# Softmax sums of three step pairs in eight added up on GpSimd, in an encoder layer with attention and a recurrence

### Which function is being tuned?

```python
# D_MODEL 1024, 16 sequences of 2048, 8 query heads and 2 kv heads of 64, D_FF 2816
u = rms_norm(h, norm_mix)
q, k, v, xl, gl = split(u @ w_in)                      # 512 | 128 | 128 | 512 | 512
q, k = rope(rms_norm(q)), rope(rms_norm(k))
# attention, no mask
s = einsum('bkgqd,bksd->bkgqs', q, k) * 64 ** -0.5
p = softmax(s, axis=-1)
attn = einsum('bkgqs,bksd->bkgqd', p, v)
# recurrence, forward and backward, over a width-4 convolution of xl
lru = (scan_forward(conv(xl)) + scan_backward(conv(xl))) * gelu(gl)
h = h + concat(rms_norm(attn), rms_norm(lru)) @ w_out
u = rms_norm(h, norm_ffn)
h = h + (silu(u @ w_gate) * (u @ w_up)) @ w_down
```

### What does the change do?

In blocks 8 to 31 of 32, pairs 0, 2 and 4 of a block's eight no longer have their four sum matmuls. GpSimd adds the exponentials of these pairs into one f32 tile `p_sum` of 128x1024 (`add`, five operations a block), then writes it as a high and a low bf16 part (`split`, four operations on 512 columns); four matmuls with ones take the parts in at pair 7. The exponential that reuses a buffer waits for the addition as well, the last pair waits for the split, and the first addition of a block waits for the last pair of the block before. The second halves of the parts lie in `p_sum` itself. `osb` and `osm`, which `o` fills, have one buffer instead of two, and `o` waits for the store of the block before. The ring of down-projection weights has 3 and 6 buffers instead of 4 and 7 in its first two stages. The scheduler's costs, ranks, shifts and paces have new values, so that the order of items differs throughout the kernel; these number tables are left out but for the paces.

```diff
-RING_EARLY, RING_MID, RING_LATE = (6, 4, 2), (10, 7, 2), (16, 11, 4)
+ADDED = (0, 2, 4)
+ADD_FROM, ADD_TO = 8, 32
+RING_EARLY, RING_MID, RING_LATE = (6, 3, 2), (10, 6, 2), (16, 11, 4)
 MID, LATE = 4, 4
...
-RELEASE_EARLY = -0.4832
-PACE = 3.0213
-C1_AT = ((0, 8), (0, 21), (1, 20), (2, 21))
+RELEASE_EARLY = -0.7048
+PACE = 2.7857
+C1_AT = ((0, 8), (0, 20), (1, 18), (2, 21))
+
+
+def added(i):
+
+    return ADD_FROM <= i // 16 < ADD_TO and i % 16 // 2 in ADDED
+
+
+def adds_done(i):
+
+    m, pairs = i // 16 - ADD_FROM, ADDED.index(i % 16 // 2) + 1
+    return (2 * len(ADDED) - 1) * m + 2 * pairs - 1
 
...
     if kind == "exp":
         i = NSTEP * g + item[2]
-        return [score_of(i)] + ([("pv",) + divmod((i - NPB) | 1, NSTEP)] if i >= NPB else [])
+        j = (i - NPB) | 1
+        return [score_of(i)] + ([("pv",) + divmod(j, NSTEP)] if i >= NPB else []) + ([("add",) + divmod(j, NSTEP)] if added(j) else [])
+    if kind == "add":
+        i = NSTEP * g + item[2]
+        before = [("pv",) + divmod(i - 2, NSTEP)] if i % 16 == 1 else [("add", g, item[2] // 16 * 16 + 2 * ADDED[ADDED.index(i % 16 // 2) - 1] + 1)]
+        return [("exp",) + item[1:], ("st", 7, 5), ("st", 7, 13)] + before
+    if kind == "split":
+        return [("add", g, 16 * item[2] + 2 * ADDED[-1] + 1)]
     if kind == "pv":
         s, si = item[1:]
         n = 16 * s + si // 16
         free = [("o",) + divmod(n - 1, 16)] if si % 16 == 1 and n else []
         c = 4 * s + si % 16 // 4
+        if si % 16 == 15 and added(16 * n):
+            free = [("split", s, si // 16)]
         return [("exp", s, si), ("ev", c, 1)] + free
     if kind == "o":
         n = 16 * g + item[2]
-        return [("pv", g, 16 * item[2] + 15)] + ([("os",) + divmod(n - 2, 16)] if n > 1 else [])
+        return [("pv", g, 16 * item[2] + 15)] + ([("os",) + divmod(n - 1, 16)] if n else [])
     if kind == "os":
...
-PACE_FROM = 193
+PACE_FROM = 181
...
-        osb = [RB.alloc([128, 512], F32) for _ in range(2)]
-
-        osm = [RB.alloc([128, 512], F32) for _ in range(2)]
+        osb = RB.alloc([128, 512], F32)
+        osm = RB.alloc([128, 512], F32)
+        p_sum = RB.alloc([128, 1024], F32)
...
+        high, low = [RD.alloc([128, 512], BF16)], [RD.alloc([128, 512], BF16)]
+        high.append(p_sum.bitcast(BF16)[:, 0:512])
+        low.append(p_sum.bitcast(BF16)[:, 512:1024])
...
                     for e in range(2):
                         for f in range(4):
-                            mm(bank(4)[32 * f:32 * f + 32, :], lhsT=V[s][:, kc - 1 + e, 32 * f:32 * f + 32],
+                            ins = mm(bank(4)[32 * f:32 * f + 32, :], lhsT=V[s][:, kc - 1 + e, 32 * f:32 * f + 32],
                                rhs=Pb[(i - 1 + e) % NPB][:, 512 * (f // 2):512 * (f // 2) + 512], start=kc - 1 + e == 0,
                                stop=kc - 1 + e == 15)
-                    for e in range(2):
-                        for u in range(2):
-                            part = 64 * e + 32 * u
-                            ins = mm(bank(5)[part:part + 32, :], lhsT=ones_bf[:, 0:32],
-                                     rhs=Pb[(i - 1 + e) % NPB][:, 512 * u:512 * u + 512], start=kc == 1, stop=kc == 15)
+                    split = added(16 * n)
+                    if not added(i):
+                        for e in range(2):
+                            for u in range(2):
+                                part = 64 * e + 32 * u
+                                ins = mm(bank(5)[part:part + 32, :], lhsT=ones_bf[:, 0:32],
+                                         rhs=Pb[(i - 1 + e) % NPB][:, 512 * u:512 * u + 512],
+                                         start=kc == (3 if split else 1), stop=kc == 15 and not split)
+                    if split and kc == 15:
+                        q.wait_ge(p_split, 4 * (n - ADD_FROM + 1))
+                        for e in range(2):
+                            for u in range(2):
+                                part = 64 * e + 32 * u
+                                ins = mm(bank(5)[part:part + 32, :], lhsT=ones_bf[:, 0:32], rhs=(low if e else high)[u],
+                                         start=False, stop=True)
                     ins.then_inc(weighed, 2)
...
                     q.wait_ge(weighed, ((i - NPB) | 1) + 1)
+                    if added((i - NPB) | 1):
+                        q.wait_ge(p_added, adds_done((i - NPB) | 1))
                     q.wait_ge(scored, i + 1)
                     q.at(act(out=Pb[i % NPB], in_=bank(pair(i)[0], 1024), func=AF.Exp, scale=0.125)).then_inc(exped, 1)
...
                     n = 16 * s + blk
-                    q.wait_ge(osb_out[n % 2], 16 * (n // 2))
-                    q.wait_ge(sum_out[n % 2], 32 * (n // 2))
+                    if n:
+                        q.wait_ge(osb_out[(n - 1) % 2], 16 * ((n - 1) // 2 + 1))
+                        q.wait_ge(sum_out[(n - 1) % 2], 32 * ((n - 1) // 2 + 1))
                     q.wait_ge(weighed, 16 * n + 16)
-                    q.at(engine.tensor_copy(out=osb[n % 2], in_=bank(4))).then_inc(o_out, 1)
-                    engine.tensor_copy(out=osm[n % 2], in_=bank(5)).then_inc(o_out, 1)
+                    q.at(engine.tensor_copy(out=osb, in_=bank(4))).then_inc(o_out, 1)
+                    engine.tensor_copy(out=osm, in_=bank(5)).then_inc(o_out, 1)
...
+                elif kind == "add":
+                    s, si = item[1:]
+                    i, n = NSTEP * s + si, 16 * s + si // 16
+                    if i % 16 == 1:
+                        if n == ADD_FROM:
+                            mixer_space(q)
+                        else:
+                            q.wait_ge(weighed, 16 * n)
+                        q.wait_ge(p_split, 4 * (n - ADD_FROM))
+                    done = adds_done(i) - 2
+                    if i % 16 == 1:
+                        q.wait_ge(exped, i + 1)
+                        q.at(engine.tensor_tensor(out=p_sum, in0=Pb[(i - 1) % NPB], in1=Pb[i % NPB], op=ALU.add)).then_inc(p_added, 1)
+                    else:
+                        for e in range(2):
+                            q.wait_ge(exped, i + e)
+                            q.wait_ge(p_added, done + e)
+                            q.at(engine.tensor_tensor(out=p_sum, in0=p_sum, in1=Pb[(i - 1 + e) % NPB], op=ALU.add)).then_inc(p_added, 1)
+                elif kind == "split":
+                    s, blk = item[1:]
+                    m = 16 * s + blk - ADD_FROM
+                    q.wait_ge(p_added, (2 * len(ADDED) - 1) * (m + 1))
+                    for u in range(2):
+                        part = p_sum[:, 512 * u:512 * u + 512]
+                        q.wait_ge(p_split, 4 * m + 2 * u)
+                        q.at(engine.tensor_copy(out=high[u], in_=part)).then_inc(p_split, 1)
+                        q.wait_ge(p_split, 4 * m + 2 * u + 1)
+                        q.at(engine.tensor_tensor(out=low[u], in0=part, in1=high[u], op=ALU.subtract)).then_inc(p_split, 1)
...
-                    starts(q.at(engine.dma_start(out=at_d[s][qc, j], in_=osb[n % 2])), osb_out[n % 2])
+                    starts(q.at(engine.dma_start(out=at_d[s][qc, j], in_=osb)), osb_out[n % 2])
                     for e in range(2):
                         starts(engine.dma_start(out=sm_d[s][qc, e, j].rearrange("(u t) -> u t", u=2),
-                                                in_=osm[n % 2][64 * e:64 * e + 64:32, :]), sum_out[n % 2])
+                                                in_=osm[64 * e:64 * e + 64:32, :]), sum_out[n % 2])
```

More of the change, by code:

```diff
@@ L95 @@
 KINDS = {
[2 rows of a table removed]
[2 rows of a table added]
     "gu": ("PE", 1.75), "dn": ("PE", 2.4), "xsq": ("ACT", 0.708), "xr": ("ACT", 1.393), "ev": ("ACT", 0.6),
-    "qr": ("ACT", 1.35), "exp": ("ACT", 1.02), "tanh": ("ACT", 0.612), "decay": ("ACT", 1.1), "root": ("ACT", 1.1),
-    "mr": ("ACT", 1.35), "hr": ("ACT", 1.35), "hsq": ("ACT", 0.59), "gt": ("ACT", 0.6), "u": ("DVE", 0.72),
+    "qr": ("ACT", 1.35), "exp": ("ACT", 1.017), "tanh": ("ACT", 0.612), "decay": ("ACT", 1.1), "root": ("ACT", 1.1),
+    "mr": ("ACT", 1.35), "hr": ("ACT", 1.35), "hsq": ("ACT", 0.571), "gt": ("ACT", 0.6), "u": ("DVE", 0.72),
@@ L101 @@
     "qm": ("DVE", 1.428), "rot": ("DVE", 0.72), "o": ("DVE", 1.25), "sums": ("DVE", 0.294), "tap": ("DVE", 1.6),
     "gx": ("DVE", 1.6), "rx": ("DVE", 1.281), "scan": ("DVE", 2.45), "lro": ("DVE", 1.3), "att": ("DVE", 0.7),
-    "msq": ("DVE", 1.4), "mnm": ("DVE", 0.742), "ra": ("DVE", 0.71), "hadd": ("DVE", 0.7), "u2": ("DVE", 0.596),
-    "gs": ("DVE", 0.72), "ff": ("DVE", 0.72), "hd": ("DVE", 0.72), "st": ("POOL", 0.456), "tap0": ("POOL", 1.95),
+    "msq": ("DVE", 1.4), "mnm": ("DVE", 0.75), "ra": ("DVE", 0.71), "hadd": ("DVE", 0.642), "u2": ("DVE", 0.596),
@@ L105 @@
+    "gs": ("DVE", 0.72), "ff": ("DVE", 0.72), "hd": ("DVE", 0.759), "st": ("POOL", 0.456), "tap0": ("POOL", 1.95),
```

(23 more changed lines are left out.)

### What did one profiled run look like?

One profiled execution on the slowest core, in us unless ns is written; L12 is line 12 of the kernel. 1 busy time (PEld: TensorE's weight loads), 2 busy tenths in 40 slices (PEclk: granted clock), 3 DMA queues, 4 the chain that ended last, 5 costly groups with the idle time before them and its releaser, 6 DMA issues.

```text
span 1866.9 us, 38171 instructions; the slowest of 8 cores (1843.6 to 1866.9 us)
## 1 busy us (share of the span) xinstructions
PE 1706.5 (91%) x15314; PEld 706.0 (38%) x15314; DVE 959.0 (51%) x1237; ACT 1091.7 (58%) x1368; POOL 270.7 (15%) x295
## 2 busy tenths in 40 slices
PE   5999877856798989889999899999999999999998
PEld 2444322311233333333333334444444444444443
DVE  2555565765637476362263632576754565444231
ACT  3777997999677987987779767463221131131110
POOL 2223334452001112110011100130000000000000
PEclk9999978878899999999999999999999999999999
DMA  9786797998655455463443653577896675755622
GB/s 183 207 224 197 158 163 139 153 153 168 179 150 125 130 138 179 141 180 108 127 136 117 170 153 104 163 216 224 238 297 184 191 237 154 224 168 166 185 75 84
DMA packets 168809, 312.19 MB, mean 167 GB/s; under 512 B 32704, under 2 KB 45248, under 8 KB 168640
## 3 DMA queue, kind: packets, MB, share of 16 engines
q1 hardware_dynamic: 130832, 248.22, 47.3%
q0 software_dynamic: 37808, 61.54, 15.8%
HBM read 282.64 MB, written 70.12 MB: 189 GB/s over the span
## 4 chain that ended last, share of the span: by engine, by line
PE 69%; ACT 11%; DMA 10%; issue 4%; DVE 4%; SPq 1%; POOL 0%; POOLq 0%; DVEq 0%; ACTq 0%
PE ps_all L991 33%; PE ps_all L993 16%; PE ps_all L1022 7%; PE ps_all L1050 5%; ACT arena L1171 5%; PE ps_all L1066 4%; DMA arena<-gl_d 2%; DMA arena<-xT 2%; DMA arena<-rs_d 2%; PE ps_all L1072 2%; DMA lr_d<-arena 1%; ACT arena L1183 1%; DMA gl_d<-arena 1%; ACT L1171 1%; ACT L1195 1%
## 5 line engine op out<-in xcount | busy, mean ns | idle before, releaser
L991 PE MATMUL ps_all<-arena 128*128 128x512 bf16 x3050 | 661.1, 379 | 1.4 <-ACT arena L1124 0.7
L1171 ACT ACTIVATE arena<-ps_all 128x1024 bf16<-128x1024 f32 x512 | 499.1, 1030 | 98.9 <-PE ps_all L1050 97.1
L991 PEld LDWEIGHTS ps_all<-arena 128*128 128x128 bf16 x3050 | 298.0, 98 | 361.3 <-issue 2.7
L993 PE MATMUL ps_all<-arena 128*32 128x512 bf16 x6744 | 401.0, 384 | 12.4 <-DVE arena L1382 9.3
L1223 ACT ACTIVATE arena<-ps_all 128x512 f32<-128x512 f32 x176 | 105.4, 599 | 402.0 <-PE ps_all L991 346.8
L993 PEld LDWEIGHTS ps_all<-arena 128*32 128x32 bf16 x6744 | 181.9, 98 | 202.1 <-issue 29.3
L1382 DVE SCALAR_TENSOR_TENSOR arena<-arena,ps_all 128x512 f32<-128x512 f32 x176 | 120.5, 685 | 253.2 <-ACT arena L1223 253.0
L1050 PE MATMUL ps_all<-arena 64*128 64x512 bf16 x1024 | 172.8, 399 | 81.6 <-ACT arena L1171 80.6
L1022 PE MATMUL ps_all<-arena 128*128 128x512 bf16 x832 | 204.9, 394 | 10.9 <-DVE arena L1271 4.6
L1389 DVE SCALAR_TENSOR_TENSOR arena<-arena,ps_all 128x512 bf16<-128x512 f32 x176 | 120.7, 687 | 113.4 <-PE ps_all L993 76.8
L1066 PE MATMUL ps_all<-arena 128*32 128x512 bf16 x2048 | 165.6, 402 | 7.3 <-DVE arena L1279 6.7
(11 more groups left out here) (73 smaller groups left out, 1349.9 us busy)
## 6 DMA issues: line engine op xcount, KB each, us to landing
arena<-wg_s SPq DMA_DIRECT2D x176, 256.0 KB, 2.8
arena<-wu_s SPq DMA_DIRECT2D x176, 256.0 KB, 2.7
arena<-wd_s SPq DMA_DIRECT2D x128, 352.0 KB, 3.6
arena<-xT SPq DMA_DIRECT2D x64, 512.0 KB, 8.4
arena<-wo_s SPq DMA_DIRECT2D x64, 256.0 KB, 3.9
outT<-arena POOLq DMA_DIRECT2D x64, 256.0 KB, 3.3
xl_d<-arena POOLq DMA_DIRECT2D x32, 256.0 KB, 5.4
gl_d<-arena POOLq DMA_DIRECT2D x32, 256.0 KB, 7.8
```

The source lines that it names most:

```text
L991: return mm(out, lhsT=w, rhs=rhs, start=start, stop=stop)
L993: ins = mm(out[32 * f:32 * f + 32, :], lhsT=w[:, 32 * f:32 * f + 32], rhs=rhs, start=start, stop=stop)
L1171: q.at(act(out=Pb[i % NPB], in_=bank(pair(i)[0], 1024), func=AF.Exp, scale=0.125)).then_inc(exped, 1)
```

### How fast was the old version?

| | |
|---|---|
| median of 3 runs | 1868.43 us (1867.15 to 1868.86) |
| the profiled execution's own time | 1868.69 us |
| its span, slowest core | 1866.9 us (cores 1843.6 to 1866.9) |
| TensorE busy, granted clock | 1706.5 us (91%), 0.966 |
| ScalarE busy | 1091.7 us (58%) |
| VectorE busy | 959.0 us (51%) |
| GpSimd busy | 270.7 us (15%) |
| chain that ended last | TensorE 69%, ScalarE 11%, DMA 10%, issue 4%, VectorE 4% |

### What happened to the run time?

The edit cost 3.0% of the run time.

The changed kernel takes 1926.66 us (median of 4 runs) against 1868.64 us: it is slower, ratio 1.0303, 95% interval 1.0282 to 1.0323.

A forecast was written before the change was run, and what follows sets the result against it. The prediction took TensorE to bound the kernel where the change acts. From 1868.4 us it took 9.8 for removed sum matmuls and added 1 for stalls, giving 1859.6, predicted as 1860 us, range 1852 to 1870.

The forecast's parts named there:

- TensorE bounds the stage, so work taken from it shows in the end: In the stretch ending at 1191 us, dropping net 48 groups of sum matmuls frees 10.6 us of TensorE; 9.8 us shows.
- An addition takes 1.94 us: Blocks 8 to 31: each GpSimd addition takes 1.94 us, so five a block make 9.7 us.
- the split about 4 us a block: GpSimd's split into high and low parts, at half the columns, was estimated to add 4 us a block.
- GpSimd is 60% busy: With additions and split in the changed blocks, GpSimd would be some 60% busy.
- Exponentials stall on buffers for about 1 us: Buffers return after 7.0 us with about 2 us of slack; recurrence work sometimes uses it up, costing 1 us.
- The rival on which the forecast of 1875 us rested: Additions take twice as long, stalling exponentials 0.7 us a block, 17 us: about 1875 us; chance of slower overall 0.12.
- The ring, the single eviction buffers and the new order: Smaller ring and single eviction buffers cost nothing as blocks last long; the new order moves a microsecond or two either way.
- The sum: Whole kernel: 1868.4 us less 9.8 for TensorE's dropped matmuls plus 1 for stalls gives 1859.6 us.

### Why the prediction failed: additions on GpSimd hold up VectorE, which TensorE waits for

The kernel became 3.03% slower, 58 us, where 1860 us, 0.5% faster, was forecast. The main cause: while GpSimd reads its operands in SBUF, VectorE's operations with two SBUF inputs are held up, and TensorE waits for VectorE. VectorE's busy time rose from 959.0 to 1050.6 us for the same 1237 instructions, and TensorE's waits for it in the attention stage from 17.8 to 59.4 us. Two variants of the changed kernel show it. With each addition replaced by two memsets of its size and each operation of the split by one, which write at least as much but read nothing, GpSimd was busy for 548 us and the kernel took 0.9975 of the time before (0.9921 to 1.0029). With copies in the place of the memsets, same count and same waits but one read each, it took 1.0185 (1.0167 to 1.0204), and VectorE was busy for 1015.6 us against 961.0.

- *TensorE bounds the stage, so work taken from it shows in the end.* Right as far as it goes, but its size is poorly measured. With the new order kept, all sums back on TensorE and no additions on GpSimd, the median span over the cores was 1862.5 us, and with memsets in place of the additions 1852.4 us: 10.1 us, where 9.8 had been forecast. With the additions cut to four columns it was 1858.7 us, only 3.8 us less, and the ratios of the times do not show the gain, so the closeness of 10.1 to 9.8 may be luck.
- *An addition takes 1.94 us, the split about 4 us a block, GpSimd is 60% busy.* The share is right, the addition undersized by almost a fifth: undisturbed additions took about 2.13 us and the mean was 2.30, the split 4.5 us a block (two casts of 0.82 and two subtractions of 1.41 us), and GpSimd was busy for 418 of 711 us, 59%.
- *Exponentials stall on buffers for about 1 us.* Three microseconds too small: 4.1 us in five waits. The rival on which the forecast of 1875 us rested, additions twice as long, did not come about.
- *The ring, the single eviction buffers and the new order cost nothing, or a microsecond or two either way.* With the three of them kept and all sums on TensorE, the median span over the cores was 1862.5 us against 1856.0 for the kernel before, some 6 us, and the ratio of the times 0.9975 (0.9928 to 1.0022). With the scheduler's old numbers and the full additions the kernel took 1.0335 of the time before, so the order was not to blame for the loss.
- *The sum counted TensorE, GpSimd and ScalarE only.* This is the step that failed. It has no term for VectorE: its times, and TensorE's waits for it, were put at no change without a reason. VectorE's busy time grew by 91.6 us, and TensorE's waits for it by 41.6 us. The strongest way to the other side was sought in additions that stall the exponentials; the harm came past them, through an engine that the change does not touch.

Where the 55 us of longer span went, slowest core beside slowest core: TensorE was idle for 53.2 us more, 41.6 of them in waits for VectorE. Its busy time should have fallen by some 10 us and rose by 1.6 instead, at a granted clock of 0.951 against 0.966. The variant with memsets has the same order of items and shows where. In both the first operation for the sums starts on GpSimd at 528.0 us. From there to the last exponential the changed kernel took 710.5 us and the variant 655.6, which is 54.9 of the 58.4 us between their spans. For the same 427 instructions VectorE was busy in this stretch for 422.6 us against 332.7. TensorE was idle for 38.4 us more, and busy for 16.5 us more for the same matmuls, at a granted clock of 0.96 against 0.99. The lower clock is seen behind a gap: after one wait of 7.17 us for VectorE it was 0.50, that is 1.2 GHz, where it had been 1.00 before. Over the whole span the mean clock of the slowest core with memsets was 0.961. That gaps and not GpSimd's activity lower the clock was read from the traces and not tried by itself. Also open is how much of the loss comes from GpSimd being busy for longer: 652 us with additions and 629 with copies, against 548 with memsets. In the chain that ended last GpSimd holds 0% with additions, where VectorE holds 11%, but 2% with copies.

The Trainium skill, on its page "SBUF — State Buffer", section "Who interferes with whom", says that a VectorE instruction with two SBUF inputs contends with a GpSimd instruction that reads SBUF, but not with one that only writes it, since the second input comes over a read interface that both share. The runs agree on both halves: the square, whose two operands are both in SBUF, took 950 ns in the mean with additions, 860 with copies, 746 with memsets and 717 before, while the multiply with one PSUM operand took 685 ns in all four. The Trainium skill, on the same page, section "Summary: rules for kernel authors", says that of two such instructions the second to issue is blocked until the first has finished. The trace agrees where a square that takes 0.69 us alone took 2.44 us, began after the addition beside it began and ended 0.55 us after it ended.

### What carries over to other kernels?

An idle engine is not free to use: before work is moved to GpSimd, look which VectorE groups take both inputs from SBUF, and what waits behind them in VectorE's queue. Count the moved reads as time that may be added to VectorE's, here 92 us for 382 us more busy time on GpSimd, and ask whether TensorE has slack for it. A cheap test ahead of the full change is to put memsets and copies of the same size in the place of the work: their difference estimates the price of the reads, as far as the copies are no longer than the memsets (here 1.20 against 0.95 us).

### What did the runs show of the hardware?

- VectorE's scan and its other two-SBUF-input operations on 128x1024 f32 were held up too: the scan 2425 to 2576 ns in the mean, the multiply-add of the convolution 1396 to 1587 ns.
- It is enough that both inputs lie in SBUF; they need not be two tiles. The square that went from 717 to 950 ns reads the same tile twice.
- The hindrance is mutual: an addition on GpSimd took 2.12 us at best, 2.30 in the mean and 4.00 at most. Two additions in a row took 7.20 us where VectorE's scan beside them took 4.11. Memsets of the same size all took 0.94 to 0.96 us.
- Two adjacent cores had a granted clock of 0.81 from 50 to 200 us, while the six others, two of them on the same die, had 0.96 to 0.98. This was in the variant with additions on four columns, ahead of its first addition; the cause stays open.
